# Attention scores with 64-row matmul pairs for the low query plane, and the output gate moved from VectorE to ScalarE and GpSimd

## The chip, the core and the metric

One core of a Trainium2 chip runs the whole program. The metric is the device time of that core in microseconds (us), lower is better.

## The reference, cut to what matters

The model is two mixer layers (a spatially gated half and a grouped-query attention half), followed by a gated-linear-attention layer and a feed-forward layer, on one sequence of 1024 tokens with 1024 features, all in float32. The change is in the attention half of the two mixer layers:

```python
q = rmsnorm(q.reshape(b, s, 8, 64), qn_g); k = rmsnorm(k.reshape(b, s, 2, 64), kn_g)
q, k = apply_axial_rope(q, tables), apply_axial_rope(k, tables)
sc = jnp.einsum('bqkgd,bskd->bkgqs', qblk, k).astype(jnp.float32) * 64 ** -0.5
p = jax.nn.softmax(sc, axis=-1)
o = jnp.einsum('bkgqs,bskd->bqkgd', p, v)
```

There are 8 query heads of 64 features, 2 key heads (4 query heads share one) and no mask: every query block of 128 tokens meets all 1024 keys. The attention output is multiplied by a gate (silu of a projection) before the output projection.

## The kernel before, in words

**Two planes.** A float32 operand is used as a sum of a high plane (rounded by ScalarE to the type that TensorE multiplies in one pass) and a low plane (what is left, by VectorE). Most products in the kernel are therefore three matmuls (lines 199 to 201).

**Scores.** A head has only 64 features, and the array has 128 rows. So `KT_st` holds, for a key head, the high plane of the keys in partitions 0 to 63 and their low plane in partitions 64 to 127. The query head is copied twice side by side (`TWICE`, by GpSimd, lines 1097 to 1100) and transposed by TensorE (`turn_head`, line 934), so that `QT_hi` (ScalarE, `q_hi`, line 1027) and `QT_lo` (VectorE, `q_lo`, line 1105) hold the same 64 rows in both halves. One 128-row matmul with `QT_hi` gives high·high + high·low (line 970), one with `QT_lo` gives low·high + low·low (line 971). Each covers 512 keys, so a tile of 128 queries takes four such matmuls into two PSUM banks.

**Order of the work.** There are 64 tiles per layer (8 heads of 8 query blocks), and one hand-written order of steps n = 0 to 69 on each engine, linked by semaphores. In step n TensorE does the scores of tile n, then transposes the probabilities of tile n-2 (`turn_p`, line 983, eight matmuls of 128 columns through two PSUM banks), in odd steps brings the output of the pair three pairs back into token order (`turn_o`, line 947), then half of the product of values with the probabilities of a pair of tiles (`values`, lines 998 and 999, 256 columns), and in steps with n mod 8 = 2 or 4 of all heads but the last the transposes of half of the next query head (`turn_head`). VectorE does in step n, in this order: `q_lo` if a head was turned in step n-1, the row maximum of tile n (line 1131), the low plane of the transposed probabilities of tile n-2 (line 1144, two halves), the reciprocal of its row sum (line 1147), and in odd steps the scaling and gating of two output tiles straight from PSUM (line 1159). ScalarE does: `q_hi` if a head was turned in step n-1, the high plane of the probabilities of tile n-2 (line 1058, two halves), the exponential of tile n with its row sum (line 1064), in odd steps the copy of a pair's output (line 1076).

**Waits that matter here.** `scores(n)` waits for the exponential of tile n-2, whose banks it overwrites. `turn_p(m)` waits for the exponential of tile m, and before either half for VectorE's reading of the same bank for tile m-1. `turn_o` waits for all low query planes turned so far (`lo_done`, line 943), since it shares bank 6 with `turn_head`. Banks: 0 to 3 scores of two tiles, 4 and 5 transposed probabilities, 6 head turns and outputs, 7 the product with the values.

In the rows, two tiles n = e (even) and n = o = e+1 form a pair of steps. A pair in which a head is turned in the even step is called a turning pair below (14 of the 32 pairs of a layer); the other 18 are plain pairs.

Of the kernel before, what the change touches and what calls it, by code (L numbers as in the profile page):

```python
# [844 lines left out]
class Attention:  # L845
# [5 lines left out]
    def __init__(self, prog, inp):  # L851
# [7 lines left out]
        self.KT_hi = prog.at("KT_hi", [P, SEQ], kb + 88, F32R)  # L859
# [3 lines left out]
        self.pair_ident = prog.at("pair_ident", [P, HD], kb + 92.75)  # L863
        self.PT_hi = prog.at("PT_hi", [P, 2, TT, 2 * P], 16, F32R)
# [14 lines left out]
        self.ident_made = prog.sem("pair_ident_made")  # L879
        self.s_ready = prog.sem("s_ready")  # L880
# [11 lines left out]
    NT = H_B * TT  # L892
    SCALE = HD ** -0.5
# [13 lines left out]
    def out_cols(self, g, j):  # L907

        c = g % 2 * P + j * HD
        return self.p.ps[:, 6, c:c + HD]  # L910

# [8 lines left out]
    def turn_head(self, pe, item, half, outs=0):  # L920

        n = 2 * item + half
        if item <= KV:
            pe.wait_ge(self.doubled_first, item + 1)
        else:
            pe.wait_ge(self.doubled, item - KV)
        if n < 2:
            pe.wait_ge(self.inp.ya_done, self.turn_bank(n) + 1)
        else:
            pe.wait_ge(self.lo_done, n - 1 if item <= KV else n)  # L930
        if outs:
            pe.wait_ge(self.o_done, 2 * outs)
        for j in range(4):
            mm = self.p.nc.tensor.transpose(self.p.ps[:, self.turn_bank(n), j * P:(j + 1) * P],  # L934
                                            self.TWICE[:, item % 2, half * 4 + j, :], self.p.ident[:])
        mm.then_inc(self.turned, 1)

    def turn_o(self, pe, g, n):

        pe.wait_ge(self.ot_taken, g + 1)  # L940
        if g >= 1:
            pe.wait_ge(self.o_done, 2 * g)
        pe.wait_ge(self.lo_done, 2 * (KV + 1) + sum(self.turns_head(m) for m in range(n)))
        if g == 0:
            pe.wait_ge(self.ident_made, 1)
        for j in range(2):
            mm = self.p.nc.tensor.matmul(self.out_cols(g, j), self.OT[:, g % 2, j * P:(j + 1) * P],  # L947
                                         self.pair_ident[:], start=True, stop=True)
        mm.then_inc(self.o_ready, 1)
# [5 lines left out]
    def pe(self, pe):  # L955
        prog, nc, NT = self.p, self.p.nc, self.NT

        def scores(n):
            head, t = n // TT, n % TT
            if t == 0:  # L960
                pe.wait_ge(self.lo_done, 2 * (KV + head) + 2)
                pe.wait_ge(self.k_top, 2 * KV)
            if n >= 2:
                pe.wait_ge(self.exp_done, n - 1)
            else:
                self.gates(pe, 2 * n + 2)
            for half in range(2):
                keys = self.KT_st[:, head // (H_B // KV), half * 512:(half + 1) * 512]
                out = prog.ps[:, 2 * (n % 2) + half, :]
                nc.tensor.matmul(out, self.QT_hi[:, head % 2, t * P:(t + 1) * P], keys, start=True, stop=False)  # L970
                mm = nc.tensor.matmul(out, self.QT_lo[:, head % 2, t * P:(t + 1) * P], keys, start=False, stop=True)  # L971
            mm.then_inc(self.s_ready, 1)
# [58 lines left out]
    def act_first(self, act):  # L1031
        prog, nc = self.p, self.p.nc
        act.wait_ge(self.inp.ya_done, H_A)
        for i in range(2 * KV):
# [6 lines left out]
            nc.scalar.activation(self.KT_hi[HD:P, cols], prog.ps[HD:P, self.turn_bank(i), :], ACT.Copy  # L1041
# [4 lines left out]
    def act(self, act):  # L1046
        prog, nc, NT = self.p, self.p.nc, self.NT
        QKV = self.inp.QKV
        for n in range(NT + 6):
# [21 lines left out]
            if n % 2 == 1 and 5 <= n < NT + 5:  # L1071
                g = (n - 5) // 2
                act.wait_ge(self.ot_ready, g + 1)
                if g >= 2:
                    act.wait_ge(self.o_ready, g - 1)
                nc.scalar.activation(self.OT[:, g % 2, :], prog.ps[:, 7, 0:256], ACT.Copy).then_inc(self.ot_taken, 1)
            if NT <= n < NT + 4:
# [15 lines left out]
    def pool(self, pool):  # L1093
        nc = self.p.nc
        for item in range(KV + 1, KV + H_B):
            head = item - KV
            pool.wait_ge(self.turned, 2 * item - 2)
            src = self.inp.QKV[:, :, head * HD:(head + 1) * HD]
            nc.gpsimd.tensor_copy(self.TWICE[:, item % 2, :, 0:HD], src)
            nc.gpsimd.tensor_copy(self.TWICE[:, item % 2, :, HD:], src).then_inc(self.doubled, 1)  # L1100
# [9 lines left out]
    def dve_first(self, dve):  # L1110
# [3 lines left out]
        for i in range(2 * KV):  # L1114
# [3 lines left out]
                                    plane(self.KT_hi[HD:P, i % 2 * 512:(i % 2 + 1) * 512]), ALU.subtract  # L1118
# [4 lines left out]
    def dve(self, dve):  # L1123
        prog, nc, NT = self.p, self.p.nc, self.NT
        QKV, G = self.inp.QKV, self.inp.G
        for n in range(NT + 6):
# [11 lines left out]
            if 2 <= n < NT + 2:  # L1138
# [8 lines left out]
                nc.vector.reciprocal(self.inv[:, m:m + 1], self.sm[:, m:m + 1]).then_inc(self.inv_done, 1)  # L1147
# [3 lines left out]
            if n % 2 == 1 and n >= 7:  # L1151
# [3 lines left out]
                for j in range(2):  # L1155
                    m = 2 * g + j
                    head, t = m // TT, m % TT
                    dst = G[:, t, head * HD:(head + 1) * HD]
                    nc.vector.scalar_tensor_tensor(dst, self.out_cols(g, j), self.inv[:, m:m + 1], dst, ALU.mult,
                                                   ALU.mult).then_inc(self.o_done, 1)  # L1160


class MixerOut:
# [56 lines left out]
    def pe_first(self, pe):  # L1220
# [10 lines left out]
        def rows_ready(pe):  # L1231
            pe.wait_ge(att.o_done, att.NT)
# [1483 lines left out]
```

## Time and profile before

| | |
|---|---|
| median of 3 runs | 2303.51 us (2303.42 to 2306.13) |
| the profiled execution's own time | 2303.42 us |
| its span, first to last instruction | 2301.7 us |
| TensorE busy / weight loads busy | 2267.3 us (99%) / 1919.2 us (83%) |
| VectorE / ScalarE / GpSimd busy | 1077.5 us (47%) / 888.7 us (39%) / 274.1 us (12%) |
| granted TensorE clock, mean | 0.999 of 2.4 GHz |
| scores of the two attention layers | from 271.9 to about 467 us and from about 831 to 1026 us |

The span is the time from the first to the last instruction; the execution's own time is 1.7 us longer. A matmul's end is modelled in the profile, so two matmuls overlap in their records, and the spacing of their starts is what one costs. A line such as "x8" merges eight instructions in a row. A bracket at the end of a line is the idle time of that engine before it and what ended it.

### The profile page before, as it was taken

Reading aid. Unit: us, or ns where it says so; the run is one execution under the profiler, and the core shown is the slowest. Engines: PE = TensorE matmul, PEld = TensorE weight load, DVE = VectorE, ACT = ScalarE, POOL = GpSimd, SP = SyncE. Lnnn points to the kernel's source line nnn. Section 1 sums busy time; section 2 is a strip of 40 time slices with the busy share of each in tenths; the row PEclk is TensorE's granted clock in tenths of the full one; section 3 lists DMA queues with packets and bytes.
Section 4 is the critical chain, followed back from the end, with each engine's and each line's share of the span. In section 5 each row is a group of like instructions: output and inputs, shape, how many; then the busy total and the mean of one; then the engine's idle time right before and its main releaser. Section 6 shows DMA issues by size and latency. Waiting matters only on the chain.

```text
span 2301.7 us, 28551 instructions
## 1 busy us (share of the span) xinstructions
PE 2267.3 (99%) x11640; PEld 1919.2 (83%) x11640; DVE 1077.5 (47%) x1439; ACT 888.7 (39%) x1426; POOL 274.1 (12%) x276
## 2 busy tenths in 40 slices
PE   8999999999999999999999999999999999999998
PEld 7887799988888779998788898887888888888887
DVE  4313399954433259983624252335334344342343
ACT  5222477744322257773434152323222222222232
POOL 0097200000029600000013020000000000000000
PEclk9999999999999999999999999999999999999999
DMA  6111000043311000003421101222111111124232
GB/s 202 37 55 37 1 1 1 1 138 116 90 53 56 19 1 1 1 9 121 147 60 37 64 19 37 100 94 90 39 55 55 36 55 50 41 101 146 92 128 73
DMA packets 104210, 141.48 MB, mean 61 GB/s; under 512 B 11670, under 2 KB 65094, under 8 KB 104102
## 3 DMA queue, kind: packets, MB, share of 16 engines
q1 hardware_dynamic: 104102, 139.97, 18.4%
q8 instruction: 76, 1.25, 0.2%
q14 instruction: 32, 0.26, 0.0%
HBM read 123.18 MB, written 16.78 MB: 61 GB/s over the span
## 4 chain that ended last, share of the span: by engine, by line
PE 95%; DVE 3%; ACT 1%; issue 1%; DMA 0%; DVEq 0%; SPq 0%; ACTq 0%
PE ps L199 24%; PE ps L201 24%; PE ps L200 24%; PE ps L983 5%; PE ps L998 3%; PE ps L999 3%; PE ps L970 2%; PE ps L971 2%; PE ps L947 1%; PE ps L275 1%; PE ps L228 1%; PE ps L934 1%; PE ps L1962 1%; PE ps L684 1%; PE ps L1971 1%
## 5 line engine op out<-in xcount | busy, mean ns | idle before, releaser
L199 PE MATMUL ps<-w_hi,hT_hi 128*128 128x512 f32 (+1 forms) x1760 | 678.5, 386 | 2.4 <-DVE hT_lo L238 1.4
L201 PE MATMUL ps<-w_hi,hT_lo 128*128 128x512 f32 (+1 forms) x1760 | 671.9, 382 | 0.0
L200 PE MATMUL ps<-w_lo,hT_hi 128*128 128x512 f32 (+1 forms) x1760 | 671.5, 382 | 0.0
L183 DVE TENSOR_TENSOR w_lo<-w_raw,w_hi 128x2048 fp32r<-128x2048 f32 x89 | 207.7, 2334 | 539.9 <-ACT w_hi L167 537.3
L199 PEld LDWEIGHTS ps<-w_hi,hT_hi 128*128 128x128 f32 x1760 | 331.2, 188 | 66.9 <-issue 2.1
L201 PEld LDWEIGHTS ps<-w_hi,hT_lo 128*128 128x128 f32 x1760 | 331.0, 188 | 64.5
L200 PEld LDWEIGHTS ps<-w_lo,hT_hi 128*128 128x128 f32 x1760 | 331.4, 188 | 62.5 <-issue 0.5
L167 ACT ACTIVATE w_hi<-w_raw 128x2048 fp32r<-128x2048 f32 x71 | 135.9, 1914 | 504.4 <-PE ps L201 504.4
L199 PE MATMUL ps<-hT_hi,w_hi 128*128 128x512 f32 x832 | 324.1, 390 | 2.1 <-DVE hT_lo L290 1.7
L201 PE MATMUL ps<-hT_hi,w_lo 128*128 128x512 f32 x832 | 323.7, 389 | 0.0
L200 PE MATMUL ps<-hT_lo,w_hi 128*128 128x512 f32 x832 | 323.7, 389 | 0.0
L199 PEld LDWEIGHTS ps<-hT_hi,w_hi 128*128 128x128 f32 x832 | 156.2, 188 | 34.7 <-issue 1.9
L200 PEld LDWEIGHTS ps<-hT_lo,w_hi 128*128 128x128 f32 x832 | 156.2, 188 | 32.3
L201 PEld LDWEIGHTS ps<-hT_hi,w_lo 128*128 128x128 f32 x832 | 156.2, 188 | 32.3
L1131 DVE TENSOR_REDUCE nmx<-ps 128x1 f32<-128x1024 f32 x128 | 156.2, 1222 | 51.3 <-PE ps L971 51.3
L1058 ACT ACTIVATE PT_hi<-ps 128x512 fp32r<-128x512 f32 x256 | 139.2, 596 | 71.0 <-PE ps L983 71.0
L1144 DVE TENSOR_TENSOR PT_lo<-ps,PT_hi 128x512 fp32r<-128x512 f32 x256 | 164.2, 683 | 1.8 <-ACT PT_hi L1058 1.5
L1064 ACT ACTIVATE PR<-ps,nmx 128x1024 f32<-128x1024 f32 x128 | 143.3, 1119 | 10.1 <-DVE nmx L1131 10.1
L998 PE MATMUL ps<-PT_hi,VS 128*128 128x256 f32 x512 | 137.9, 302 | 0.0
L2575 DVE SCALAR_TENSOR_TENSOR A<-ps,CW,A 128x1023 f32 (+3 forms) x44 | 56.4, 1282 | 174.1 <-ACT A L2481 170.0
L983 PEld LDWEIGHTS ps<-ident,PR 128*128 128x128 f32 x1024 | 118.8, 140 | 22.1 <-ACT PR L1064 2.8
L983 PE MATMUL ps<-ident,PR 128*128 128x128 f32 x1024 | 133.1, 273 | 3.7 <-DVE PT_lo L1144 3.7
(203 smaller groups left out, 2363.9 us busy)
## 6 DMA issues: line engine op xcount, KB each, us to landing
w_raw<-in_ffn_w_up SPq DMA_DIRECT2D x44, 512.0 KB, 5.0
w_raw<-in_ffn_w_down SPq DMA_DIRECT2D x22, 1024.0 KB, 5.0
w_raw<-in_w_in SPq DMA_DIRECT2D x21, 1024.0 KB, 5.1
x_mid<-X SPq DMA_DIRECT2D x24, 512.0 KB, 2.9
w_raw<-in_gla_w_in SPq DMA_DIRECT2D x12, 1024.0 KB, 5.2
X<-in_x SPq DMA_DIRECT2D x16, 512.0 KB, 7.0
w_raw<-in_w_out SPq DMA_DIRECT2D x8, 1024.0 KB, 6.7
X<-x_mid SPq DMA_DIRECT2D x16, 512.0 KB, 7.5
```

What stands on the lines that cost most here:

```text
L167: self.p.nc.scalar.activation(self.p.w_hi[:, slot, 0:stream.size], self.p.w_raw[:, slot, 0:stream.size], ACT.Copy).then_inc(self.hi_ready, 1)
L183: engine.tensor_tensor(self.p.w_lo[:, slot, 0:size], self.p.w_raw[:, slot, 0:size], plane(self.p.w_hi[:, slot, 0:size]), ALU.subtract).the ...
L199: nc.tensor.matmul(out, a_hi, b_hi, start=first, stop=False)
L200: nc.tensor.matmul(out, a_hi, b_lo, start=False, stop=False)
L201: return nc.tensor.matmul(out, a_lo, b_hi, start=False, stop=last)
L983: mm = nc.tensor.transpose(prog.ps[:, 4 + half, j * P:(j + 1) * P], self.PR[m % 3][:, k * P:(k + 1) * P], prog.ident[:])
L998: nc.tensor.matmul(prog.ps[:, 7, 0:256], v, self.PT_hi[:, g % 2, k, :], start=(k == 0), stop=False)
L999: mm = nc.tensor.matmul(prog.ps[:, 7, 0:256], v, self.PT_lo[:, g % 2, k, :], start=False, stop=(k == TT - 1))
L1058: nc.scalar.activation(self.pt_of(self.PT_hi, m, half), self.bank_of(half), ACT.Copy).then_inc(self.pt_hi, 1)
L1064: nc.scalar.activation(self.PR[n % 3][:].rearrange("p (a b) -> p a b", a=2), prog.ps[:, 2 * (n % 2):2 * (n % 2) + 2, :], ACT.Exp, bias=sel ...
L1131: nc.vector.tensor_reduce(self.nmx[:, n:n + 1], prog.ps[:, 2 * (n % 2):2 * (n % 2) + 2, :], AX.XY, ALU.max, negate=True).then_inc(self.max ...
L1144: nc.vector.tensor_tensor(self.pt_of(self.PT_lo, m, half), self.bank_of(half), plane(self.pt_of(self.PT_hi, m, half)), ALU.subtract).then_ ...
```

## The change

It does four things.

1. **Low queries by 64 rows.** The 128-row matmul with `QT_lo` over 512 keys is replaced by one with its lower 64 rows against the high keys 0 to 511 (partitions 0 to 63 of `KT_st`), and one with its upper 64 rows against the high keys 512 to 1023, which are now kept in partitions 64 to 127 (`KT_up`). The two use different halves of the array's rows and different PSUM banks. This leaves out the product of the low query plane with the low key plane; the number of instructions stays at four per tile.
2. **Order.** In an even step the low matmuls of tile n end its scores, and those of tile n+1 follow at once, as the first into their banks; the high ones of tile n+1 come in step n+1 and end them. So the even step now waits for the exponential of tile n-1 ahead of the low matmuls of tile n+1, where before it was the odd step that waited for it.
3. **Outputs.** In odd steps ScalarE scales two 128x64 outputs out of PSUM into a new tile `OS` (behind its copy of line 1076), and GpSimd multiplies them with the gate in SBUF. The last two pairs of a layer stay on VectorE as before. Waits for bank 6 now ask for ScalarE's reading (`o_taken`).
4. **Reciprocals** of two tiles are taken in one instruction, and GpSimd's doubling of a head is placed in its own loop of steps.

```diff
+        self.KT_up = prog.at("KT_up", [P, KV, SEQ // 2], kb + 88, F32R)
+        self.OS = prog.at("OS", [P, 2, 2, HD], kb + 93)
+    LAST_GATED = H_B * TT // 2 - 2
...
+    def low_keys(self, i):
+        return self.KT_up[HD:P, i // 2, :] if i % 2 else self.QT_hi[HD:P, 1, 0:SEQ // 2]
...
+        def high_scores(n):
+            head, t = n // TT, n % TT
+            if t == 0:
+                pe.wait_ge(self.lo_done, 2 * (KV + head) + 2)
+                pe.wait_ge(self.k_top, 2 * KV)
+            if n % 2 == 0:
+                if n >= 2:
+                    pe.wait_ge(self.exp_done, n - 1)
+                else:
+                    self.gates(pe, 2)
+            for half in range(2):
+                mm = nc.tensor.matmul(prog.ps[:, 2 * (n % 2) + half, :],
+                                      self.QT_hi[:, head % 2, t * P:(t + 1) * P],
+                                      self.KT_st[:, head // (H_B // KV), half * 512:(half + 1) * 512],
+                                      start=(n % 2 == 0), stop=(n % 2 == 1))
+            return mm
+
+        def low_scores(n, first):
+            head, t = n // TT, n % TT
+            g, tok = head // (H_B // KV), slice(t * P, (t + 1) * P)
+            nc.tensor.matmul(prog.ps[:, 2 * (n % 2), :], self.QT_lo[0:HD, head % 2, tok],
+                             self.KT_st[0:HD, g, 0:512], start=first, stop=not first)
+            return nc.tensor.matmul(prog.ps[:, 2 * (n % 2) + 1, :], self.QT_lo[HD:P, head % 2, tok],
+                                    self.KT_up[HD:P, g, :], start=first, stop=not first)
+
+        def scores(n):
+            mm = high_scores(n)
+            if n % 2 == 1:
+                mm.then_inc(self.s_ready, 1)
+                return
+            low_scores(n, False).then_inc(self.s_ready, 1)
+            if n >= 2:
+                pe.wait_ge(self.exp_done, n)
+            else:
+                self.gates(pe, 4)
+            low_scores(n + 1, True)
...
(ScalarE, after its copy of line 1076)
+            if n % 2 == 1 and n >= 7 and (n - 7) // 2 < self.LAST_GATED:
+                g = (n - 7) // 2
+                act.wait_ge(self.o_ready, g + 1)
+                act.wait_ge(self.inv_done, 2 * g + 2)
+                if g >= 2:
+                    act.wait_ge(self.o_done, 2 * g - 2)
+                for j in range(2):
+                    m = 2 * g + j
+                    nc.scalar.activation(self.OS[:, g % 2, j, :], self.out_cols(g, j), ACT.Copy,
+                                         scale=self.inv[:, m:m + 1]).then_inc(self.o_taken, 1)
...
(GpSimd, in the same steps)
+                    pool.wait_ge(self.o_taken, m + 1)
+                    nc.gpsimd.tensor_tensor(self.gated(m), self.OS[:, g % 2, j, :], self.gated(m), ALU.mult
+                                            ).then_inc(self.o_done, 1)
...
(VectorE)
-                nc.vector.reciprocal(self.inv[:, m:m + 1], self.sm[:, m:m + 1]).then_inc(self.inv_done, 1)
+                if m % 2 == 1:
+                    nc.vector.reciprocal(self.inv[:, m - 1:m + 1], self.sm[:, m - 1:m + 1]).then_inc(self.inv_done, 2)
...
-            if n % 2 == 1 and n >= 7:
+            if n % 2 == 1 and n >= 7 and (n - 7) // 2 >= self.LAST_GATED:
```

## Rows read from the trace of the kernel before

**Rows 1.** Page, part 1: busy time of each engine, share, instructions.
```profile
PE 2267.3 (99%) x11640; PEld 1919.2 (83%) x11640; DVE 1077.5 (47%) x1439; ACT 888.7 (39%) x1426; POOL 274.1 (12%) x276
```

**Rows 2.** Windows view, 40 us inside the first attention stage.
```profile
340.00:380.00 40.00, 39.97 (x296) 36.69 (x295) 35.94 (x67) 31.66 (x61) 1.17 (x2) 1.00 0.01 1
```

**Rows 3.** Timeline, a plain pair: start, us, engine, line, operation, form, count.
```profile
344.38 0.39 PE L970 MATMUL ps<-KT_st,QT_hi 128*128 128x512 f32 x1
...
345.31 1.03 PE L983 MATMUL ps<-ident,PR 128*128 128x128 f32 x8
...
346.71 1.29 DVE L1144 TENSOR_TENSOR PT_lo<-ps,PT_hi 128x512 fp32r<-128x512 f32 x2
...
347.14 0.40 PE L970 MATMUL ps<-KT_st,QT_hi 128*128 128x512 f32 x1
...
348.07 1.04 PE L983 MATMUL ps<-ident,PR 128*128 128x128 f32 x8
348.27 1.23 DVE L1131 TENSOR_REDUCE nmx<-ps 128x1 f32<-128x1024 f32 x1 [0.20 <-PE ps L971]
348.70 1.09 ACT L1058 ACTIVATE PT_hi<-ps 128x512 fp32r<-128x512 f32 x2 [0.52 <-PE ps L983]
...
348.94 0.56 PE L947 MATMUL ps<-pair_ident,OT 128*128 128x64 f32 x4
...
349.67 1.12 ACT L1064 ACTIVATE PR<-ps,nmx 128x1024 f32<-128x1024 f32 x1
...
350.34 0.40 PE L970 MATMUL ps<-KT_st,QT_hi 128*128 128x512 f32 x1
...
350.67 0.46 DVE L1159 SCALAR_TENSOR_TENSOR G<-ps,inv,G 128x64 f32<-128x64 f32 x2
```

**Rows 4.** Timeline, the turning pair right behind it.
```profile
351.27 1.04 PE L983 MATMUL ps<-ident,PR 128*128 128x128 f32 x8
...
351.96 1.09 ACT L1058 ACTIVATE PT_hi<-ps 128x512 fp32r<-128x512 f32 x2 [0.81 <-PE ps L983]
...
352.93 1.12 ACT L1064 ACTIVATE PR<-ps,nmx 128x1024 f32<-128x1024 f32 x1
...
353.45 0.48 PE L970 MATMUL ps<-KT_st,QT_hi 128*128 128x512 f32 x1
353.76 0.39 PE L971 MATMUL ps<-KT_st,QT_lo 128*128 128x512 f32 x1
...
354.02 0.61 ACT L1027 ACTIVATE QT_hi<-ps 128x512 fp32r<-128x512 f32 x1
...
354.66 0.69 DVE L1105 SCALAR_TENSOR_TENSOR QT_lo<-ps,QT_hi 128x512 fp32r<-128x512 f32 x1 [0.64 <-ACT QT_hi L1027]
...
355.27 1.21 DVE L1131 TENSOR_REDUCE nmx<-ps 128x1 f32<-128x1024 f32 x1
355.50 0.63 PE L947 MATMUL ps<-pair_ident,OT 128*128 128x64 f32 x4
...
356.52 1.12 ACT L1064 ACTIVATE PR<-ps,nmx 128x1024 f32<-128x1024 f32 x1 [0.34 <-DVE nmx L1131]
...
356.98 0.40 PE L970 MATMUL ps<-KT_st,QT_hi 128*128 128x512 f32 x1
...
357.53 0.19 ACT L1064 ACTIVATION_READ_ACCUMULATOR PR<-ps,nmx 128x1 f32 x1
...
357.91 1.03 PE L983 MATMUL ps<-ident,PR 128*128 128x128 f32 x8
```

**Rows 5.** Waits view, 300 to 460 us: waiter, releaser, us in total, times, longest.
```profile
PEld ps L947 <- issue: 2.7, 12, 0.2
```

**Rows 6.** Timeline, TensorE released by an exponential while the stage fills.
```profile
275.26 0.19 ACT L1064 ACTIVATION_READ_ACCUMULATOR PR<-ps,nmx 128x1 f32 x1
...
275.50 0.50 PE L970 MATMUL ps<-KT_st,QT_hi 128*128 128x512 f32 x1 [1.65 <-ACT PR L1064]
```

**Rows 7.** Groups by line and form, whole span: a scaled PSUM read, a GpSimd product.
```profile
L655 ACT ACTIVATE QKV<-ps,xstat 128x256 f32<-128x256 f32 x16 | 7.3, 479 | 9.2 <-PE ps L201 8.9 <-DVE xstat L319 0.4
...
L823 POOL TENSOR_TENSOR rot<-QKV,rope 128x160 f32<-128x160 f32 x64 | 37.3, 614 | 1.3
```

More of the change, by code:

```diff
@@ L858, in __init__ @@
         self.QT_hi = prog.at("QT_hi", [P, 2, SEQ], kb + 80, F32R)
-        self.KT_hi = prog.at("KT_hi", [P, SEQ], kb + 88, F32R)
+        self.KT_up = prog.at("KT_up", [P, KV, SEQ // 2], kb + 88, F32R)
         self.nmx = prog.at("nmx", [P, 64], kb + 92)
@@ L879, in __init__ @@
         self.ident_made = prog.sem("pair_ident_made")
+        self.o_taken = prog.sem("o_taken")
         self.s_ready = prog.sem("s_ready")
@@ L892, with gated @@
     NT = H_B * TT
+    LAST_GATED = H_B * TT // 2 - 2
+    def gated(self, m):
+        return self.inp.G[:, m % TT, m // TT * HD:(m // TT + 1) * HD]
     SCALE = HD ** -0.5
@@ L931, in turn_head @@
         if outs:
-            pe.wait_ge(self.o_done, 2 * outs)
+            pe.wait_ge(self.o_taken, 2 * outs)
         for j in range(4):
@@ L941, in turn_o @@
         if g >= 1:
-            pe.wait_ge(self.o_done, 2 * g)
+            pe.wait_ge(self.o_taken, 2 * g)
         pe.wait_ge(self.lo_done, 2 * (KV + 1) + sum(self.turns_head(m) for m in range(n)))
@@ L956, in pe @@
         prog, nc, NT = self.p, self.p.nc, self.NT
-        def scores(n):
+        def high_scores(n):
             head, t = n // TT, n % TT
@@ L962, in scores @@
                 pe.wait_ge(self.k_top, 2 * KV)
+            if n % 2 == 0:
[22 more added lines that the diff above has]
+            low_scores(n, False).then_inc(self.s_ready, 1)
             if n >= 2:
-                pe.wait_ge(self.exp_done, n - 1)
+                pe.wait_ge(self.exp_done, n)
             else:
[L966 to L972, printed above, removed]
+                self.gates(pe, 4)
+            low_scores(n + 1, True)
         def turn_p(m):
@@ L1040, in act_first @@
                 act.wait_ge(self.lo_done, i - 1)
-            nc.scalar.activation(self.KT_hi[HD:P, cols], prog.ps[HD:P, self.turn_bank(i), :], ACT.Copy
+            nc.scalar.activation(self.low_keys(i), prog.ps[HD:P, self.turn_bank(i), :], ACT.Copy
                                  ).then_inc(self.hi_done, 1)
@@ L1093, in pool, with double @@
     def pool(self, pool):
[L1094 to L1100, printed above, removed]
+        nc, NT = self.p.nc, self.NT
+        self.double(pool, 1)
+        for n in range(NT + 6):
+            if n % TT == 0 and n // TT + 2 < H_B:
+                self.double(pool, n // TT + 2)
+            if n % 2 == 1 and n >= 7 and (n - 7) // 2 < self.LAST_GATED:
+                g = (n - 7) // 2
+                for j in range(2):
+                    m = 2 * g + j
+                    pool.wait_ge(self.o_taken, m + 1)
+                    nc.gpsimd.tensor_tensor(self.gated(m), self.OS[:, g % 2, j, :], self.gated(m), ALU.mult
+                                            ).then_inc(self.o_done, 1)
+    def double(self, pool, head):
+        nc, item = self.p.nc, KV + head
+        pool.wait_ge(self.turned, 2 * item - 2)
+        src = self.inp.QKV[:, :, head * HD:(head + 1) * HD]
+        nc.gpsimd.tensor_copy(self.TWICE[:, item % 2, :, 0:HD], src)
+        nc.gpsimd.tensor_copy(self.TWICE[:, item % 2, :, HD:], src).then_inc(self.doubled, 1)
     def q_lo(self, dve, head, half):
@@ L1117, in dve_first @@
                                     prog.ps[HD:P, self.turn_bank(i), :],
-                                    plane(self.KT_hi[HD:P, i % 2 * 512:(i % 2 + 1) * 512]), ALU.subtract
+                                    plane(self.low_keys(i)), ALU.subtract
                                     ).then_inc(self.lo_done, 1)
@@ L1156, in dve @@
                     m = 2 * g + j
[L1157 to L1160, printed above, removed]
+                    nc.vector.scalar_tensor_tensor(self.gated(m), self.out_cols(g, j), self.inv[:, m:m + 1],
+                                                   self.gated(m), ALU.mult, ALU.mult
+                                                   ).then_inc(self.o_taken, 1)
+        nc.vector.tensor_copy
 class MixerOut:
@@ L1231, in rows_ready @@
         def rows_ready(pe):
-            pe.wait_ge(att.o_done, att.NT)
+            pe.wait_ge(att.o_done, 2 * att.LAST_GATED)
+            pe.wait_ge(att.o_taken, att.NT)
         mm = pe_first_half(self.p, pe, w.slot(0), (0, 1, 2, 3), most_turned, att.last_output, all_turned, rows_ready,
```

## The prediction

> **What bounds the kernel now.** I first read the busy shares: TensorE is busy 99% of the span, no other engine half [rows 1]. Then the attention stages alone, since only they change: inside one, TensorE is busy 39.97 of 40 us, VectorE 35.9, ScalarE 31.7, GpSimd 1.2 [rows 2]. So TensorE sets the pace, with VectorE and ScalarE close behind it, and a shorter matmul stream may run into them. Which wait would end last then is only seen in the timeline, so I read one plain pair and one turning pair of steps, and measured each from the start of `turn_p` of its even step (called 0 below).
>
> Plain pair [rows 3], 345.31 to 351.27: 5.96 us. TensorE: `turn_p` and `values` to 1.83, scores of tile o to 2.76, `turn_p` 0.87, `turn_o` and `values` 1.40 (348.94 to 350.34), scores of the next even tile 0.93. Scores take 2 x 0.93, eight matmuls of 0.23 each, with no gap. VectorE and ScalarE stand waiting for TensorE in it (0.20 and 0.52 us in brackets).
>
> Turning pair [rows 4], 351.27 to 357.91: 6.64 us. Here a chain through ScalarE and VectorE counts already: 0 `turn_p`, 0.69 high plane of the probabilities, 1.66 exponential, 2.75 `q_hi`, 3.39 `q_lo`, which ends at 4.08, and 4.23 `turn_o`, which waits for `q_lo`. The waits view has this wait for all 12 such pairs of its stretch, 0.2 us each [rows 5]. TensorE is thus not free to run ahead in nearly half of the pairs.
>
> **The change, part by part.**
>
> *Scores.* Per pair the two low tiles took 4 x 0.23 = 0.93 us. If the halves of the array work side by side they take 2 x 0.23 = 0.46. To this comes S, all that switching between 128-row and 64-row work costs in a pair: going in, going back, and the lag of the second matmul of a pair behind the first. No row shows a 64-row matmul, so S is bounded. From below: 0, if all weight loads hide behind running matmuls. From above: both ways the array empties and then loads; a 512-column matmul's record is 0.39 where the next starts 0.23 later, a tail of 0.16, and the bare transposes come 0.87/8 = 0.11 apart, which I take for an unhidden load; 2 x (0.16 + 0.11) = 0.54. The nearest row is the change of kind that the kernel makes today, from transposes to 512-column matmuls in the turning pair: 353.45 to 353.76 is 0.31 instead of 0.23, so 0.08 [rows 4]. Twice that is 0.16, and half of a load for the lag is 0.05: I take S = 0.21. (The record's end is modelled, so 0.16 of tail is an estimate.)
>
> *Plain pair, new.* 1.83 + 0.46 (high, tile o) + 0.87 + 1.40 + 0.46 (high, next even tile) + 0.46 + S = 5.48 + S, a gain of 0.48 - S. Do the other engines allow it? VectorE: its two low planes end at 2.69 (346.71 + 1.29), about 0.05 earlier in the new order because the row maximum before them starts earlier against `turn_p`; then row maximum 1.22, to 3.86. ScalarE: `turn_p` of tile o now starts at 2.29, high plane +0.63, exponential +0.97, so 3.89; done 1.20 later (356.52 to 357.72, with the read of the sum) = 5.09. TensorE needs it for the low matmuls of the next odd tile, which come at 1.83 + 0.46 + 0.87 + 1.40 + 0.46 + 0.23 = 5.25. Release takes 0.05 (275.45 to 275.50, [rows 6]): 5.14. The new wait is met, with 0.1 us to spare.
>
> *Turning pair, new.* The gain at tile o's scores lies before `turn_o`, and that still waits for `q_lo`, whose chain is unchanged: 4.23 stays. The 0.46 saved there becomes idle time ahead of line 947. Behind it: 1.48 (355.50 to 356.98) = 5.71, high 0.46 = 6.17, low of the even tile 0.23 = 6.40. Now the new wait bites: the exponential of tile o ends at 357.72 - 351.27 = 6.45, plus 0.05 = 6.50. Then 0.23 and what S adds behind it: against 6.64 a turning pair loses S less 0.01, plus up to 0.1 if the switch in is nearly free. So no gain in these pairs, a loss of about S.
>
> *Count.* Per layer 18 plain pairs, the first in the filling, where TensorE waits for others anyway: 2 x 17 = 34. Turning pairs 14, less the first two, in the filling: 2 x 12 = 24. Net = -34 x (0.48 - S) + 24 x S = -16.3 + 58 S, plus 24 x (0.1 - switch in), at most 2.4. With S = 0.21: -16.3 + 12.2 + 0.5 (switch in 0.08) = -3.6 us. Even at S = 0 it is only -16.3 + 2.4 = -13.9.
>
> *Filling.* At step 2 the new wait holds `turn_p` of tile 0 by some 0.4 us, but its low plane is late by more, behind VectorE's work on the values: 0 to +0.8 for both layers; I take 0.5.
>
> *Outputs to ScalarE and GpSimd.* VectorE loses 0.46 per pair [rows 3] and a reciprocal; it is not what TensorE waits for in either chain (in the turning pair it stands idle 0.64 before `q_lo`), so this gives 0 by itself. Its cover: if VectorE became the bound, this would be worth up to 34 x 0.2. ScalarE gains two scaled reads of 64 columns, each under the 0.48 of 256 columns [rows 7], I take 0.3, together 0.55 with their overlap, placed after the copy of the output. ScalarE idles 0.81 before the next high plane [rows 4] and the shorter pair leaves about 0.3 of it: 0, hidden; if that cover were gone, each 0.1 us over costs 0.1 per pair, 3 us in all. Behind it in ScalarE's queue is only that high plane; `turn_head` and `turn_o`, which wait for `o_taken`, come 1.4 us and more later. GpSimd takes two products of 64 columns, each under 0.61 [rows 7], in an engine idle in 39 of 40 us; nobody waits for them before the end of the layer, and the last two pairs stay on VectorE. 0. The doubled heads are moved behind these products, yet due a whole head later: 0. No DMA is moved.
>
> Sum: -3.6 + 0.5 = -3.1, against the profiled execution's own 2303.4: 2300.3. That execution stands 0.1 below the median of the runs, which is nothing here.
>
> A rule that speaks against the change: the Trainium skill, TensorEngine Tiling (Array Packing), Key Properties, says that a change of tiling mode drains TensorE. This trace has no such change and can't show it; it would put S at the end of the bound above, and the sum at about +15 (rival 2). The Trainium skill, TensorE: Matmul & The Clock Gate, Part 3, has matmuls in different row groups start about 4 ns apart; no row here shows it either, and by it the lag in S would vanish, which moves the estimate by 0.05 x 58 = 2.9 us down.
>
> **The rivals.**
>
> 1. *Cheap switches.* S below 0.14: the reordered loads hide, as 512-column matmuls hide them today (no gap in eight in a row). Then -16.3 + 58 x 0.10 + 1 = -9.5, or 2294; down to -13.9. For it: 0.23 us of matmul is twice a load. Against it: the 0.08 at each change of kind today.
> 2. *The array empties at each switch.* Place: between high and low scores, and between low scores and `turn_p`, in all pairs. Price 0.27 a switch: S = 0.54, -16.3 + 31.3 = +15, or 2318.5. It decides from where S passes 0.36 (+4.6 us). For it: the turning pairs can't pay it back, since they gain nothing to begin with. Against it: today's changes of kind cost a third of it.
> 3. *The change doesn't do what it says: the two halves run one behind the other.* Four low matmuls still take 0.93, so S is larger by 0.46: plain pairs +S', turning pairs +0.46 + S', less the wait; with S' = 0.16 that is 34 x 0.16 + 24 x 0.62 = +20, or 2323; with S' near 0, +11.
> 4. *The new wait binds in plain pairs too*, by 0.1 to 0.2 us (release later, or ScalarE's two reads in the way): +3 to +7 on the forecast, 2303 to 2307.
>
> **How the numbers follow.** A measurement of this kernel can tell about 0.2%, 4.6 us, from no change. Forecast case (S 0.14 to 0.33, -8 to +3): 0.38, of which 0.13 lie below -4.6 and 0.25 within. Rival 1: 0.27, faster. Rival 2: 0.19 and rival 3: 0.10, slower. Rival 4: 0.06, half within, half slower. Together faster 0.40, within 0.28, slower 0.32. The forecast's own range is 2295 to 2306. The full range takes in rival 1 to its end and rival 2 with its price, and leaves out the worse half of rival 3: 2290 to 2318.5.
>
> **What would show it.** In the changed kernel's timeline: lines of the low matmuls in twos with starts under 0.1 us apart (rival 3: 0.23 apart); from the first of tile e's low matmuls to the next `turn_p` 0.46 us plus 0.1 to 0.2; plain pairs of about 5.7 us; turning pairs of 6.8 to 6.9, with TensorE idle 0.6 to 0.7 ahead of line 947 instead of 0.2, and 0.0 to 0.1 ahead of the low matmuls of the odd tile, released by the exponential. TensorE's busy share in a stage falls from 100% to about 94%. ScalarE's two reads 0.3 us each, VectorE's busy share lower, its waits longer. The forecast is wrong if a switch costs over 0.2 us or nearly nothing, or if the turning pairs get shorter than 6.6, which would mean that the chain through `q_lo` isn't what I took it for.

## The result, and the profile after

The changed kernel takes 2315.65 us (median of 6 runs, 2314.0 to 2316.96) against 2305.46 us before (6 runs): 10 us slower, ratio 1.0046 with a 95% interval of 1.0033 to 1.0059. The forecast was 2300.3. The time lies inside the stated range, and on the other side of no change.

The changed kernel's page, busy time of each engine:

```profile
span 2312.9 us, 28611 instructions
PE 2265.0 (98%) x11640; PEld 1886.8 (82%) x11640; DVE 1048.8 (45%) x1255; ACT 915.2 (40%) x1546; POOL 309.8 (13%) x396
```

Against [rows 1], VectorE has 29 us less and ScalarE and GpSimd 27 and 36 us more, as the change says, and TensorE is idle longer. In its code `turn_p` is line 1016, the high matmuls are line 981, the low ones 990 and 992, the outputs' turn 959. The waits view, 300 to 460 us of the first stage:

```profile
ACT PT_hi L1091 <- PE ps L1016: 16.9, 25, 0.8
DVE nmx L1186 <- PE ps L992: 12.5, 25, 0.7
PEld ps L1016 <- issue: 9.9, 37, 0.4
...
PEld ps L990 <- issue: 9.1, 25, 0.4
...
PEld ps L959 <- issue: 8.1, 12, 0.7
PE ps L959 <- DVE QT_lo L1160: 5.6, 12, 0.5
```

Two things are to be seen. The last two rows answer to [rows 5]: in the 12 turning pairs TensorE now stands 0.7 us (0.2 before) ahead of the outputs' turn. And the weight loads pause 25 times ahead of the low matmuls, where the view names no other engine: that is the switch. The timeline of a plain pair, which answers to [rows 3] (PE are matmuls, PEld weight loads):

```profile
342.84 1.09 PE L1016 MATMUL ps<-ident,PR 128*128 128x128 f32 x8
...
343.68 0.36 PE L1031 MATMUL ps<-PT_hi,VS 128*128 128x256 f32 x1
...
344.29 1.29 DVE L1199 TENSOR_TENSOR PT_lo<-ps,PT_hi 128x512 fp32r<-128x512 f32 x2 [0.36 <-ACT PT_hi L1091]
...
344.72 0.63 PE L981 MATMUL ps<-KT_st,QT_hi 128*128 128x512 f32 x2
345.10 0.95 PEld L1016 LDWEIGHTS ps<-ident,PR 128*128 128x128 f32 x8 [0.18 <-issue]
345.19 1.09 PE L1016 MATMUL ps<-ident,PR 128*128 128x128 f32 x8
...
346.12 0.56 PE L959 MATMUL ps<-pair_ident,OT 128*128 128x64 f32 x4
...
347.53 0.63 PE L981 MATMUL ps<-KT_st,QT_hi 128*128 128x512 f32 x2
...
348.09 0.18 PEld L990 LDWEIGHTS ps<-KT_st,QT_lo 64*128 64x128 f32 x1 [0.36 <-issue]
348.09 0.50 PE L990 MATMUL ps<-KT_st,QT_lo 64*128 64x512 f32 x1
...
348.09 0.73 PE L992 MATMUL ps<-KT_up,QT_lo 64*128 64x512 f32 x2
...
348.43 0.39 PE L990 MATMUL ps<-KT_st,QT_lo 64*128 64x512 f32 x1
...
348.75 1.09 PE L1016 MATMUL ps<-ident,PR 128*128 128x128 f32 x8
```

The two halves of a 64-row pair start together (348.09 and 348.09), so the array does work on both at once. But two high matmuls, 0.46 us of streaming, take 0.56 to the first low one, the first pair 0.34 to the second, and that 0.32 to the transposes: 0.76 for the visit to 64-row work (0.10 + 0.34 + 0.32) where two pairs stream in 0.46. That is 0.30 more, and the first transposes behind it take 0.84 (342.84 to 343.68) instead of 0.79 (345.31 to 346.10 before). S is 0.35. The plain pair takes 5.91 us, from 5.96. The timeline of a turning pair, which answers to [rows 4]:

```profile
354.66 1.09 PE L1016 MATMUL ps<-ident,PR 128*128 128x128 f32 x8
355.42 1.09 ACT L1091 ACTIVATE PT_hi<-ps 128x512 fp32r<-128x512 f32 x2 [0.79 <-PE ps L1016]
...
356.39 1.12 ACT L1097 ACTIVATE PR<-ps,nmx 128x1024 f32<-128x1024 f32 x1
...
357.48 0.61 ACT L1060 ACTIVATE QT_hi<-ps 128x512 fp32r<-128x512 f32 x1
...
358.12 0.69 DVE L1160 SCALAR_TENSOR_TENSOR QT_lo<-ps,QT_hi 128x512 fp32r<-128x512 f32 x1 [0.71 <-ACT QT_hi L1060]
...
358.96 0.63 PE L959 MATMUL ps<-pair_ident,OT 128*128 128x64 f32 x4 [0.48 <-DVE QT_lo L1160]
...
360.44 0.63 PE L981 MATMUL ps<-KT_st,QT_hi 128*128 128x512 f32 x2
360.99 0.19 ACT L1097 ACTIVATION_READ_ACCUMULATOR PR<-ps,nmx 128x1 f32 x1
361.00 0.50 PE L990 MATMUL ps<-KT_st,QT_lo 64*128 64x512 f32 x1
...
361.34 0.40 PE L990 MATMUL ps<-KT_st,QT_lo 64*128 64x512 f32 x1
...
361.67 1.09 PE L1016 MATMUL ps<-ident,PR 128*128 128x128 f32 x8
```

354.66 to 361.67 is 7.01 us, from 6.64. The chain to the outputs' turn takes 4.30 (before 4.23), and behind it come 1.48, then 1.23 of scores instead of 0.93. The new wait is met: the exponential ends at 361.18, the second low pair would come at 361.34 anyway.

Where the 11.2 us of span went (2301.7 to 2312.9), by the starts of the outputs' turns. In each kernel the first of a layer's 32 turns closes the filling, and 31 intervals follow:

| us, first layer / second | before | after | difference |
|---|---|---|---|
| first score to first outputs' turn | 20.74 / 20.75 | 22.36 / 23.25 | +1.6 / +2.5 |
| first to last outputs' turn | 190.85 / 190.84 | 194.20 / 194.52 | +3.4 / +3.7 |
| four intervals of a head, either layer | 5.96, 6.56, 6.64, 6.02 | 5.92, 6.91, 7.00, 6.00 | +0.65 |

The four differences of the first two rows make 11.1: nearly all of the loss lies in the two attention stages. The 0.65 comes six times in a layer, 3.9; the last seven intervals give 0.6 of it back, 0.4 of that in the tail (the last three).

The filling is where the new wait does bind, here in step 4 in the timeline of the first layer, and once more in step 6 (0.85 us at 290.75):

```profile
283.56 0.19 ACT L1097 ACTIVATION_READ_ACCUMULATOR PR<-ps,nmx 128x1 f32 x1
...
283.80 0.50 PE L990 MATMUL ps<-KT_st,QT_lo 64*128 64x512 f32 x1 [1.64 <-ACT PR L1097]
```

The second layer has 1.2 us more than the first, and neither part belongs to the change. Its filling is 0.9 longer because TensorE ran at half speed for a while: behind an idle time of 1.66 us (up to 840.42) its granted clock is 0.50 (1.2 GHz) from about 842.0 to 845.3, and the transposes come 0.21 us apart instead of 0.11:

```profile
842.06 1.97 PE L1016 MATMUL ps<-ident,PR 128*128 128x128 f32 x8
```

The first layer has the same idle time of 1.66 us and no such stretch. And one interval in the fifth head of the second layer is 7.21 instead of 6.91; ScalarE's high plane starts 0.29 late in it, and why stays open.

### The profile page after: what moved, and what is told of

It reads as the page before. It is cut to its first block, busy times and chain, and to the rows that moved or that the text cites. A ratio compares the mean times of both kernels' runs of the same rounds, so it can differ in the third digit from the quotient of the medians.

```text
span 2312.9 us, 28611 instructions
## 1 busy us (share of the span) xinstructions
PE 2265.0 (98%) x11640; PEld 1886.8 (82%) x11640; DVE 1048.8 (45%) x1255; ACT 915.2 (40%) x1546; POOL 309.8 (13%) x396
## 4 chain that ended last, share of the span: by engine, by line
PE 91%; ACT 4%; DVE 4%; issue 1%; DMA 0%; DVEq 0%; SPq 0%; ACTq 0%
PE ps L199 24%; PE ps L201 24%; PE ps L200 24%; PE ps L1016 4%; PE ps L1031 2%; PE ps L1032 2%; PE ps L981 2%; PE ps L990 2%; ACT PR L1097 2%; PE ps L959 1%; ACT PT_hi L1091 1%; DVE QT_lo L1160 1%; PE ps L275 1%; PE ps L228 1%; ACT QT_hi L1060 1%
## 5 line engine op out<-in xcount | busy, mean ns | idle before, releaser
L1016 PE MATMUL ps<-ident,PR 128*128 128x128 f32 x1024 | 139.4, 279 | 0.8 <-DVE PT_lo L1199 0.8
L1016 PEld LDWEIGHTS ps<-ident,PR 128*128 128x128 f32 x1024 | 113.0, 141 | 33.4 <-issue 26.6
```

The source lines that it names most:

```text
L1016: mm = nc.tensor.transpose(prog.ps[:, 4 + half, j * P:(j + 1) * P], self.PR[m % 3][:, k * P:(k + 1) * P], prog.ident[:])
```

## The experiments

All times below are medians, with the ratio to the kernel before measured on the same chip. Intervals and fillings are those of each run's profiled execution. In what follows "intervals" are the four of a head, from one outputs' turn to the next, in the order of the table (the second and third belong to the turning pairs n mod 8 = 2 and 4).

**Outputs only.** The changed kernel with `scores` as before:

```diff
-            mm = high_scores(n)
-            ...
+            for half in range(2):
+                keys = self.KT_st[:, head // (H_B // KV), half * 512:(half + 1) * 512]
+                nc.tensor.matmul(out, self.QT_hi[:, head % 2, t * P:(t + 1) * P], keys, start=True, stop=False)
+                mm = nc.tensor.matmul(out, self.QT_lo[:, head % 2, t * P:(t + 1) * P], keys, start=False, stop=True)
```

> The outputs' scaling on ScalarE and gating on GpSimd as in the changed kernel; the scores as before (128-row low matmuls, each tile in its own step). Theory A (the loss comes from the scores alone: switching between 128 and 64 rows, and score work moved behind the wait for the low query plane): within 2 us of before, turning pairs 6.6 us. Rival B (ScalarE's two extra reads per pair delay its high planes or exponentials, and through them TensorE): 4 us or more slower than before.

2304.2 us, ratio 0.9996 (0.9987 to 1.0005); intervals 5.96, 6.56, 6.64, 6.03, those of before. ScalarE's reads and GpSimd's products cost nothing. What they take off VectorE brings nothing in these intervals, and 0.4 us in the tail of each layer (last two intervals 4.10 and 6.41, before 4.44 and 6.46), too little to show in the time of the whole.

**Scores only.**

```diff
-    LAST_GATED = H_B * TT // 2 - 2
+    LAST_GATED = 0
```

> The scores in 64-row pairs and in the new order; scaling and gating stay on VectorE as before (the reciprocals stay taken in twos). Theory A: as slow as the changed kernel, 10 to 13 us over before (VectorE's 0.46 us per pair come back, at most 0.1 us per pair of it on the path). Rival B: back to within 5 us of before.

2318.3 us, ratio 1.0057 (1.0044 to 1.0071); intervals 5.92, 6.91, 7.00, 6.00, those of the changed kernel. The loss is in the scores. That this run is 2.7 us slower still than the changed kernel is not in these intervals. Its tail has 0.4 us more per layer, but its second filling is 22.33, without the half-speed stretch. From first score to last outputs' turn its two stages together are 0.5 us shorter than the changed kernel's (433.8 and 434.3). Outside them its profiled execution has two stretches at a granted clock of 0.50 that the changed kernel's doesn't have, at about 579 to 582 and 1146 to 1149, and the parts of the span they lie in are 1.4 and 1.3 us longer. So differences of 1 to 3 us between two of these runs say nothing without the intervals.

**New order with 128 rows.**

```diff
-            nc.tensor.matmul(prog.ps[:, 2 * (n % 2), :], self.QT_lo[0:HD, head % 2, tok],
-                             self.KT_st[0:HD, g, 0:512], start=first, stop=not first)
-            return nc.tensor.matmul(prog.ps[:, 2 * (n % 2) + 1, :], self.QT_lo[HD:P, head % 2, tok],
-                                    self.KT_up[HD:P, g, :], start=first, stop=not first)
+            nc.tensor.matmul(prog.ps[:, 2 * (n % 2), :], self.QT_lo[:, head % 2, tok],
+                             self.KT_st[:, g, 0:512], start=first, stop=not first)
+            return nc.tensor.matmul(prog.ps[:, 2 * (n % 2) + 1, :], self.QT_lo[:, head % 2, tok],
+                                    self.KT_st[:, g, 512:1024], start=first, stop=not first)
```

> The changed kernel with its new order, but the low matmuls over all 128 rows as before: no switch, and no gain from pairs. Theory A: plain pairs 5.96 us as before; turning pairs 4.23 to the outputs' turn + 1.48 + 0.46 + 0.93 = 7.1 us, 0.46 more than before, since two low matmuls are moved from ahead of the wait for the low query plane to behind it; 24 x 0.46 = 11 us, and 2 to 3 us in the filling, by the new wait for the exponential: 2317 to 2320. Rival C (only the switches cost, the order is free): 2303 to 2307, the time of before.

2321.6 us, ratio 1.0070 (1.0056 to 1.0084); intervals 6.02, 7.03, 7.10, 6.10. The order alone, without any switch, costs 16 us: 0.47 in each turning pair, as worked out (24 of them, 11.3), 0.07 in the plain ones, which I had not expected (34, 2.4), and 1.9 in each filling (22.61), less 0.4 in each tail. The 0.07 is a wait for VectorE, seen in a plain pair of this kernel:

```profile
345.76 1.29 DVE L1199 TENSOR_TENSOR PT_lo<-ps,PT_hi 128x512 fp32r<-128x512 f32 x2 [0.43 <-ACT PT_hi L1091]
...
346.18 0.63 PE L981 MATMUL ps<-KT_st,QT_hi 128*128 128x512 f32 x2
346.56 0.95 PEld L1016 LDWEIGHTS ps<-ident,PR 128*128 128x128 f32 x8 [0.19 <-issue]
346.65 1.11 PE L1016 MATMUL ps<-ident,PR 128*128 128x128 f32 x8
...
347.60 0.56 PE L959 MATMUL ps<-pair_ident,OT 128*128 128x64 f32 x4
```

With two score matmuls less in the odd step the transposes come 0.46 earlier, while VectorE still reads the bank of their second half until 345.76 + 1.29 = 347.05. They take 0.95 instead of 0.87. The pause in brackets is not it: the first transpose starts 0.24 behind the last score matmul, on time. The loss is in the middle of the eight. The same timeline, narrowed to 347.06 to 347.20, has the load of the fifth transpose, the first of the second half:

```profile
347.10 0.20 PEld L1016 LDWEIGHTS ps<-ident,PR 128*128 128x128 f32 x2
```

It starts 0.05 behind VectorE's end, and 0.23 behind the load before it (346.87), where 0.11 is usual; the loads run ahead of the transposes, which lose 0.07 of it. In the changed kernel the fifth load starts at 345.63, 0.05 behind VectorE's end (344.29 + 1.29 = 345.58), and the transposes take 0.93. So the 64-row pairs bring some 5.5 us (1.0070 against 1.0046), in an order that costs 16.

**Pairs in their own step.** Each tile's pair stays behind its high matmuls, and no wait is moved:

```diff
+            if n % 2 == 0 or not early(n - 1):
+                if n >= 2:
+                    pe.wait_ge(self.exp_done, n - 1)
...
+            low_scores(n, False).then_inc(self.s_ready, 1)
+            if n % 2 == 1 or not early(n):
+                return
```

with `early(n)` false for every n (in later runs a condition on n).

> 64-row pairs, but each tile's pair in its own step behind its high matmuls, as the order was before: no new wait, nothing moved, twice as many switches. Theory A: a lone pair with its switches takes 0.10 in + 0.33 + 0.05 behind = 0.48 us against 0.46 for the two 128-row matmuls; plain pairs 6.0, turning pairs 6.7; 1 to 5 us over before, so clearly faster than the changed kernel. Rival C (0.30 to 0.35 us of switching per pair of tiles, so twice as much here): plain pairs 0.2 longer than before, turning pairs 0.6 longer, some 20 us over before.

2316.8 us, ratio 1.0051 (1.0037 to 1.0065); intervals 6.20, 6.69, 6.75, 6.28. Neither theory held whole, and the time lies between the two (1 to 5 and some 20 us over before were expected, it is 11.4). The plain pairs grow by the 0.2 of rival C: my 0.48 for a lone pair was too little. A plain pair's even step in its timeline (line 984 high, 994 and 996 low, 1022 the transposes):

```profile
344.62 0.63 PE L984 MATMUL ps<-KT_st,QT_hi 128*128 128x512 f32 x2
345.18 0.50 PE L994 MATMUL ps<-KT_st,QT_lo 64*128 64x512 f32 x1
345.19 0.50 PE L996 MATMUL ps<-KT_up,QT_lo 64*128 64x512 f32 x1
...
345.62 1.09 PE L1022 MATMUL ps<-ident,PR 128*128 128x128 f32 x8
```

A lone pair takes 0.10 + 0.44, a double one 0.10 + 0.66: the second costs 0.22, and the visit costs 0.30 to 0.31 beyond its streaming, S 0.35, however many there are. The turning pairs grow by 0.12 = 0.35 - 0.23, one visit's cost and not two, as theory A has it: the odd step's visit lies in the shadow of the wait for the low query plane.

**Low pair thrice.** The same pair issued three times in the even step, to see what a visit costs by the number of pairs.

```diff
+            for _ in range(2):
+                low_scores(n, False, more=True)
             low_scores(n, False).then_inc(self.s_ready, 1)
```

> The changed kernel with the low pair of each even tile issued three times in a row; the product of the low query plane is thus counted three times in the scores of the even tiles. Theory A (a visit to 64-row work has a fixed cost of about 0.31 us, and each pair in it takes 0.23 us as one 128-row matmul does): plain pairs grow by 0.46 us to 6.38; the visit takes 1.2 us from the first low matmul... to the transposes, 0.34 + 3 x 0.23 + 0.10. Rival G (64-row pairs are slow themselves, 0.33 us each): plain pairs grow by 0.66 us.

2342.9 us (one run, without a ratio); plain intervals 6.40, so 0.48 for two more pairs. The visit, in its timeline:

```profile
346.09 0.63 PE L981 MATMUL ps<-KT_st,QT_hi 128*128 128x512 f32 x2
346.65 0.50 PE L990 MATMUL ps<-KT_st,QT_lo 64*128 64x512 f32 x1
...
347.00 0.40 PE L990 MATMUL ps<-KT_st,QT_lo 64*128 64x512 f32 x1
...
347.24 0.39 PE L990 MATMUL ps<-KT_st,QT_lo 64*128 64x512 f32 x1
...
347.47 0.39 PE L990 MATMUL ps<-KT_st,QT_lo 64*128 64x512 f32 x1
347.79 1.09 PE L1018 MATMUL ps<-ident,PR 128*128 128x128 f32 x8
```

Starts 0.35, 0.24 and 0.23 apart, then 0.32: a pair streams like one 128-row matmul, and the fixed part is 0.10 before the first start, 0.11 in the first spacing and 0.09 behind the last.

**Own step for the first head only** (`early(n)` true from n = 8).

> The changed kernel, but in the first head's eight tiles of a layer each tile's low pair stays in its own step. Theory A (in the filling the new wait costs 1.6 us per layer): 2 to 3 us faster than the changed kernel, first output turn of the first layer near 293 us instead of 294.5, all later pairs as in the changed kernel. Rival E (the filling costs nothing, it catches up): time of the changed kernel.

2313.0 us, ratio 1.0034 (1.0022 to 1.0046), 2.7 us less than the changed kernel; first outputs' turn at 293.24 (294.48 in the changed kernel), all later intervals the same. The filling is 20.97 in both layers, against 22.36 in the changed kernel (at full clock) and 20.74 before. So the filling is 3.2 us of the loss, 2.8 of it taken back here.

**Late turn, kernel before.** The outputs' turn behind the values' matmuls:

```diff
-            if n % 2 == 1 and 7 <= n < NT + 5:
-                self.turn_o(pe, (n - 7) // 2, n)
             if 4 <= n < NT + 4:
                 values(n // 2 - 2, n % 2)
+            if n % 2 == 1 and 7 <= n < NT + 5:
+                self.turn_o(pe, (n - 7) // 2, n)
```

> The kernel before, with the outputs' turn (which waits for the low query plane) placed behind the values' matmuls of its step instead of ahead of them; nothing else. Theory A (TensorE waits for the low query plane in the turning pairs, 0.2 us each): the wait is covered by the values' 1.04 us, turning pairs fall from 6.64 to 6.46 us, plain ones stay 5.96, 4 us in all: 2300 to 2302, faster than before. Rival C (that wait is no cost of its own, TensorE's stream sets the pace everywhere): no change.

2297.6 us, ratio 0.9970 (0.9958 to 0.9981): 7.6 us faster than before, 2.4 more than the best that I expected. Intervals 5.96, 6.41, 6.41, 5.96; TensorE no longer stands ahead of the turn. The last two intervals are 4.06 and 5.39 (before 4.44 and 6.46), but most of the second difference is the mark: every turn but a layer's last now starts behind the values' matmuls, 1.04 us later in its step, which shortens the last interval by that and lengthens the first filling (21.69, before 20.74). From first score to last turn, which has the mark at its old place, a layer takes 208.45 instead of 211.59: 3.1 less, 2.6 of it in the intervals of the six heads and 0.4 in the tail, which I had not counted. Both layers give 6.3 of the 7.6; the rest lies outside the attention stages, where such differences come without a cause in the code (see "Scores only"). In its timeline the low query plane ends behind the start of the values' matmuls and nobody waits:

```profile
360.50 0.69 DVE L1105 SCALAR_TENSOR_TENSOR QT_lo<-ps,QT_hi 128x512 fp32r<-128x512 f32 x1 [0.55 <-ACT QT_hi L1027]
361.09 0.36 PE L998 MATMUL ps<-PT_hi,VS 128*128 128x256 f32 x1
...
362.13 0.56 PE L947 MATMUL ps<-pair_ident,OT 128*128 128x64 f32 x4
```

**Late turn, changed kernel.** The same move there.

> The changed kernel with the same move of the outputs' turn. Theory A: the wait for the low query plane goes from the outputs' turn, but the row maximum and the exponential of the odd tile come behind the same low plane, and the new wait (low matmuls of the next odd tile for that exponential) takes its place: exponential done 6.52 us after the transposes' start, plus 0.05, plus 0.43 to the next transposes = 7.0 us, turning pairs unchanged; time as the changed kernel, 2313 to 2317, with TensorE idle ahead of the odd tile's low matmuls. Rival D (only the wait at the outputs' turn costs): turning pairs 6.5 us, 12 us faster than the changed kernel.

2317.2 us, ratio 1.0051 (1.0037 to 1.0065): no gain. The new wait has taken the place of the old one, as theory A had it. The intervals carry this and not the time: three stretches at a granted clock of 0.50 lie in the fillings of the profiled execution (about 277 to 280, 287 to 290 and 847 to 850 us). Its waits view, 300 to 460 us:

```profile
PEld ps L990 <- ACT PR L1097: 9.2, 12, 0.8
...
PE ps L990 <- ACT PR L1097: 5.4, 12, 0.5
```

In the same stretch 12 waits again, now ahead of the low matmuls for the odd tile's exponential. Intervals 5.91, 6.28, 7.00, 6.64, sum 25.83 as in the changed kernel. Rival D is out.

**Late turn and outputs moved.**

> The scores of before, the outputs' scaling on ScalarE and gating on GpSimd, and the outputs' turn behind the values' matmuls. Theory A: turning pairs 6.41 us and plain ones 5.96, as with the late turn alone; the outputs' move is worth nothing, since VectorE is not waited for: 2296 to 2299. Rival F (with the stall gone, VectorE is what is late next, and its 0.46 us per pair now count): 2 us or more faster than the late turn alone, under 2295.5.

2299.0 us, ratio 0.9969 (0.9958 to 0.9980); intervals 5.96, 6.41, 6.41, 5.96, and the tail as with the late turn alone. The outputs' move is worth nothing there.

**Order only where free, first try** (`early(n)`: n >= 8 and n mod 8 in 0, 2).

> The changed kernel, with two tiles' pairs behind each other only in steps with n mod 8 = 0 or 2 from the second head on; the other tiles have their low pair in their own step. Theory A (each visit to 64-row work costs 0.35 us and saves 0.23 per tile, and what lies behind the outputs' turn of a turning pair counts in full, what lies ahead of it not at all): per head of four pairs -0.11 -0.11 +0.12 +0.24 = +0.14 us against before, where the changed kernel has +0.67; 2306 to 2309. Rival C (only the number of visits counts: 6 per head instead of 4): slower than the changed kernel, 2318 or more.

2314.3 us, ratio 1.0042 (1.0029 to 1.0056), a miss by 5 us; intervals 5.92, 6.91, 6.75, 6.27. My reading of which pair pays was wrong: the pair with n mod 8 = 2 still has 6.91 and the one with 4 has its own-step 6.75. The low matmuls brought forward in a turning pair stand ahead of its own transposes, where its chain begins.

**Second try** (n mod 8 in 0, 6).

> As the run with the new order in steps n mod 8 = 0 or 2, but in steps n mod 8 = 0 or 6, from the second head on. Corrected theory A: the chain to the low query plane starts with the transposes of a turning pair's own even step, so what stands ahead of those transposes counts in full, and what the odd step of the same pair saves does not; the pairs in which two tiles' low matmuls must not be brought forward are the turning pairs themselves (n mod 8 = 2, 4), not those behind them. From output turn to output turn: 5.92, 6.69, 6.75, 6.00 us, sum 25.36 against 25.17 before and 25.85 in the run with 0 or 2: 2307 to 2310. Rival C (the number of visits to 64-row work counts, 6 per head in both): 2313 to 2315, as that run.

2309.3 us, ratio 1.0016 (1.0007 to 1.0025); intervals 5.92, 6.69, 6.75, 6.00, as expected to 0.01. With as many visits as the first try it is 5 us faster, so the place of the work counts as well as the number of visits.

## Why the prediction was wrong, point by point

- *What bounds the kernel*: right. TensorE's stream, and the chain through ScalarE and VectorE in the turning pairs. The late turn in the kernel before shows that this chain was a cost already.
- *The halves work side by side*: right, starts within 0.01 us. *That the change does what it says* is thereby shown, and rival 3 falls.
- *S*: the largest of the three steps that failed (the others are VectorE's wait in the plain pair and the filling). I took 0.21, from the 0.08 of today's change of kind; it measured 0.35, of which 0.30 is the visit and 0.05 the first transposes behind it. It lies between my nearest row and my upper bound. With it alone the formula gives -16.3 + 58 x 0.35 = +4.0 instead of -4.1. The first weight loads of the low matmuls start only as those matmuls start (348.09 for both), 0.36 us after the last loads, so they hide behind nothing, while eight 128-row score matmuls in a row hid theirs. The drain that the Trainium skill, TensorEngine Tiling (Array Packing), Key Properties, asks for at a change of mode fits this pause. Whether the time goes into emptying the array or into the loads that start late, no run here separates. The price is 0.30 to 0.35 us for both ways, not the 0.54 that I put on it, so rival 2 had the right place and too high a price, and stops short of the 0.36 from which I let it decide.
- *"This trace has no such change"*: wrong. The trace of before has four matmuls over 44 rows behind 128-row ones, far behind the attention stages:

```profile
1595.80 0.39 PE L201 MATMUL ps<-hT_hi,w_lo 128*128 128x512 f32 x1
1596.12 0.32 PEld L2371 LDWEIGHTS ps<-ident,craw 44*128 44x128 f32 x4 [0.35 <-issue]
```

  They start 0.32 us behind the last 512-column matmul, where 0.23 is usual, and their weight loads pause 0.35: the same 0.09 to 0.10 and the same pause as at 348.09 in the changed kernel. That was a nearer row for the way in than the change of kind that I took. The way back can't be read there, since the next 128-row matmul waits for ScalarE. That 44 rows and 64 rows are the same mode isn't shown, and the code has a wait for a transfer at that place, though the profile names none as late.
- *Plain pair*: 5.48 + S holds with 0.08 more: 5.91. I checked the row maximum and the exponential against the earlier odd step, but not the transposes themselves, whose second half waits for VectorE's low plane of the tile before. And I let that low plane end 0.05 earlier than before (2.69); in the run with 128 rows it still ends at 2.69, and in the changed kernel at 2.74, because VectorE stands 0.36 to 0.43 ahead of it for ScalarE's high plane. That is the wait which is late next. The run with 128 rows shows it by itself. A gain of 0.27 was forecast and 0.05 measured.
- *Turning pair*: right in its mechanism. The outputs' turn stays 4.2 to 4.3 behind, the saving becomes idle time of 0.7 us (0.6 to 0.7 forecast), and the pair loses about S: 0.37 instead of 0.22, the 0.30 of the visit and 0.07 in the chain to the outputs' turn (4.30 from 4.23), whose transposes start slower. The new wait, for which I had reckoned up to 0.1, does not bind.
- *Filling*: 0.5 forecast, 3.2 measured (1.6 per layer at full clock), 2.8 of it taken back by the run with the first head's pairs in their own steps. I had looked at step 2 only; the waits of 1.64 and 0.85 us come at steps 4 and 6.
- *Outputs*: right for the pairs, where they are worth nothing; in the tail of each layer they give 0.4 us that I had not looked for. ScalarE's reads take 0.326 us each (0.3 taken), GpSimd's products 0.32. Rival 4 falls for plain pairs; its wait is what the late turn in the changed kernel brings out.
- The terms put together again: 4.0 for S, 34 x 0.08 = 2.7 for VectorE's wait, 24 x 0.02 = 0.5 more in the turning pairs, 3.2 for the filling, less 0.9 for the two tails, make 9.5; measured 10.2. In the profiled execution the half-speed stretch and the one long interval add 1.2: 10.7, of 11.1. The other two steps alone would also have turned the sign: with 0.21 for S, and VectorE's wait and the filling as measured, the sum is -16.3 + 12.2 + 2.7 + 3.2 = +1.8, and not -3.1. That the time still lies inside the stated range is due to the width that rival 2 gave it, and not to the forecast case.

## What to carry to other kernels

Before a stretch of matmuls is shortened, ask for each repetition of it what stands ahead of the next wait for another engine and what behind: work taken out ahead of such a wait buys nothing, and work brought forward to the other side of it counts in full. Here that rule, applied to one line, gave 7.6 us (the outputs' turn behind the values' matmuls), while the change lost 10. And half-height matmuls pay only if enough of them follow each other: with 0.35 us per visit and 0.23 saved per pair, one loses 0.12 and two gain 0.11, of which 0.04 was left in a plain pair here. Before a price is called unseen, search the whole trace for it, and not only the stage that changes.

## What the runs showed of the hardware

- Two 64-row matmuls of 512 columns in different halves of the array start within 0.01 us of each other (348.09 and 348.09), and behind the first spacing of 0.34 further ones follow every 0.23 to 0.24 us, as 128-row ones do.
- A visit to 64-row work costs 0.30 to 0.32 us beyond its streaming, whether it holds one, two or four pairs (0.54, 0.76 and 1.24 in all), in three nearly equal parts (0.10 before, 0.11 in the first spacing, 0.09 behind), and slows the eight transposes behind it by 0.05. A step from 128 to 44 rows in the kernel before shows the same 0.09 in front (0.32 instead of 0.23).
- A TensorE instruction that had to wait for an exponential's end starts 0.05 us after it (283.75 to 283.80), as in [rows 6].
- TensorE's granted clock falls to 0.50 for some 3 us in the filling of one layer and not of the other, after the same idle time of 1.66 us, and this costs 0.9 us (23.25 and 22.36 in the changed kernel). In other profiled executions such stretches lie elsewhere or are missing, so a comparison of two spans can be off by 1 to 3 us.
